# Rounds of expert-row work placed at other points of the VectorE, TensorE and ScalarE programs

**Profile.** How to read it: one execution, slowest core, us unless ns; L and a number is a source line. 1 busy time by engine, 2 the same in 40 slices (tenths; PEclk the granted TensorE clock), 3 DMA queues, 4 the chain that set the end, 5 groups by cost and what they waited for, 6 DMA issues and landing times.

```text
span 2443.9 us, 23368 instructions
## 1 busy us (share of the span) xinstructions
PE 1713.0 (70%) x7234; PEld 1187.0 (49%) x7234; DVE 1600.5 (65%) x3441; ACT 379.3 (16%) x982; POOL 1123.6 (46%) x1124
## 2 busy tenths in 40 slices
PE   6999878999896803686557566865757776255556
PEld 5887767888684802363226334623623652011112
DVE  3328533620225499969976686799579689977774
ACT  1012501100012102211011221111122111000001
POOL 1001100200000056766775576576557667777773
PEclk9889989999896956898789788977978898678888
DMA  8646635965341678999999999999999999999996
GB/s 289 209 138 226 197 95 188 377 233 154 92 133 35 199 254 307 384 408 409 406 379 396 399 352 405 409 398 343 410 363 369 409 409 369 373 409 410 409 409 253
DMA packets 210158, 757.93 MB, mean 310 GB/s; under 512 B 23036, under 2 KB 26248, under 8 KB 209800
## 3 DMA queue, kind: packets, MB, share of 16 engines
q0 software_dynamic: 161280, 587.27, 62.5%
q1 hardware_dynamic: 48344, 167.35, 19.5%
q10 hardware_dynamic: 432, 2.03, 0.2%
HBM read 755.50 MB, written 1.07 MB: 310 GB/s over the span
## 4 chain that ended last, share of the span: by engine, by line
PE 32%; DVE 31%; DMA 15%; POOL 12%; issue 8%; ACT 2%; DVEq 0%; POOLq 0%; ACTq 0%; SPq 0%
PE psL L450 24%; POOL W L441 12%; DVE W L943 9%; DMA W<-experts_v,crow 8%; DVE Z L873 6%; DMA W<-experts_u,crow 5%; PE psO L450 3%; PE psS L450 2%; PE psT L450 1%; DMA wring<-weights 1%; DVE bias L879 1%; DVE N L873 1%; DVE Sb L873 1%; DVE bias L1363 1%; DVE Z L879 1%
## 5 line engine op out<-in xcount | busy, mean ns | idle before, releaser
L450 PE MATMUL psL<-W,con 128*128 128x512 f32 x1024 | 598.9, 726 | 324.7 <-DMA W<-experts_v,crow 282.5
L441 POOL DMA_INDIRECT W<-experts_u,crow x512 | 539.0, 1053 | 574.5 <-DVE crow L876 359.8
L943 DVE SCALAR_TENSOR_TENSOR W<-W,psL 128x1024 f32<-128x1024 f32 x512 | 608.2, 1217 | 179.4 <-DMA W<-experts_u,crow 177.5
L441 POOL DMA_INDIRECT W<-experts_v,crow x512 | 533.6, 1042 | 260.9 <-issue 138.8
L450 PEld LDWEIGHTS psL<-W,con 128*128 128x128 f32 x1024 | 212.9, 225 | 660.1 <-issue 569.5
L450 PE MATMUL psL<-N,wring 128*128 128x256 f32 x1744 | 400.0, 391 | 22.5 <-DVE N L873 12.5
L450 PEld LDWEIGHTS psL<-N,wring 128*128 128x128 f32 x1744 | 339.0, 196 | 76.4 <-issue 11.4
L873 DVE SCALAR_TENSOR_TENSOR Z<-W,crow,Z 128x1024 f32<-128x1024 f32 x252 | 323.2, 1283 | 51.9 <-DMA W<-experts_v,crow 45.9
L425 POOL DMA_DIRECT2D W<-ada x96 | 50.9, 531 | 454.5 <-DVE W L1073 453.7
L1471 ACT ACTIVATE con<-con,crow 128x128 f32<-128x128 f32 x256 | 97.7, 395 | 584.4 <-PE psL L450 317.7
L450 PE MATMUL psO<-N,wring 128*128 128x128 f32 x928 | 126.3, 294 | 64.3 <-DVE N L876 51.5
(11 more groups left out here) (208 smaller groups left out, 1575.2 us busy)
## 6 DMA issues: line engine op xcount, KB each, us to landing
wring<-weights SPq DMA_DIRECT2D x311, 512.0 KB, 5.4
W<-ada POOLq DMA_DIRECT2D x96, 512.0 KB, 5.5
W<-experts_u,crow POOLq DMA_INDIRECT x512, 6.7
W<-experts_v,crow POOLq DMA_INDIRECT x512, 6.7
W<-rel_rows SPq DMA_DIRECT2D x1, 1536.0 KB, 9.0
X<-x_dram ACTq DMA_DIRECT2D x1, 1024.0 KB, 6.1
out<-N SPq DMA_DIRECT2D x1, 1024.0 KB, 3.9
W<-rel_rows SPq DMA_DIRECT2D x1, 768.0 KB, 4.9
```

The source lines that it names most:

```text
L441: pool.indirect_dma_start(W[:, slot * D:(slot + 1) * D], None, experts_u if kind == "u" else experts_v, bass.IndirectOffsetOnAxis(ap=idx[: ...
L450: return pe.matmul(o, l, r, start=first, stop=last)
L943: dve.scalar_tensor_tensor(out=row, in0=row, scalar=1.0, in1=hps, op0=ALU.mult, op1=ALU.mult, accum_out=dots[:, col:col + 1]).then_inc(row ...
```

**Old kernel.**

| what | before |
|---|---|
| time, median of 3 runs | 2446.27 us (2444.91 to 2447.28) |
| profiled execution, its own time | 2445.57 us |
| profiled execution, its span | 2443.9 us |
| busy: TensorE / VectorE / ScalarE / GpSimd | 1713.0 / 1600.5 / 379.3 / 1123.6 us |
| mean granted clock of TensorE | 0.852 of full speed |
| chain that ended last: PE / DVE / DMA / POOL / issue | 32% / 31% / 15% / 12% / 8% |
| queue of the row gathers | 587.27 MB, 62.5% of 16 engines' span |
| queue of the weights | 167.35 MB, 19.5% |

**Computes.**

```python
def peer_ffn(h, w_q, sub_keys, u, v):          # 8 heads, top 16 of 128 x 128 experts
    q = (ht @ w_q).reshape(T, PEER_HEADS, 2, PEER_QDIM // 2)
    s = jnp.einsum('thpd,pnd->thpn', q, sub_keys)
    top_s, top_i = lax.top_k(s, PEER_TOPK)
    cand_s = top_s[:, :, 0, :, None] + top_s[:, :, 1, None, :]
    ...
    best_s, best_j = lax.top_k(cand_s.reshape(T, PEER_HEADS, -1), PEER_TOPK)
    experts = jnp.take_along_axis(cand_i.reshape(T, PEER_HEADS, -1), best_j, axis=-1)
    gates = jax.nn.softmax(best_s, axis=-1)
    def chunk(args):                            # 128 expert rows of u and of v per token
        xc, ec, gc = args
        act = jax.nn.gelu(jnp.einsum('cd,ced->ce', xc, u[ec]))
        return jnp.einsum('ce,ced->cd', gc.astype(xc.dtype) * act, v[ec])
...
for layer in range(DEPTH_2):
    h = rmsnorm(x, norm_mix[layer]) * (1.0 + sc1) + sh1
    y = even_mixer(h, ...) if layer % 2 == 0 else odd_mixer(h, ...)
    x = x + g1 * y
    h = rmsnorm(x, norm_ffn[layer]) * (1.0 + sc2) + sh2
    x = x + g2 * peer_ffn(h, w_q[layer], sub_keys[layer], u[layer], v[layer])
return rmsnorm(x, norm_final)
```

**Patch.** The total of 32 rounds for a tile stays, and so does every instruction's work; what changes is where the rounds stand. `BETWEEN`, one round of the next tile, is put ahead of the closing add of a tile; `AT_NORM` makes one round at the odd layer's norm two; `AT_OIN` makes the six rounds beside the odd input projection four; `AT_GATE` makes one round at the forget gates two; `AT_DIFF` is a new round at the norm of the differential attention, for the even tile that has a row stream running. `BESIDE` holds, for each tile, the rounds ahead of the first search, in it and in the second search. On TensorE the two rounds beside the output projections now stand behind units 3 and 7, where they stood ahead of units 0 and 4.

```diff
--- before.py
+++ after.py
@@ -368,7 +368,11 @@
                 "odd0": jobs[32:40], "odd1": jobs[40:48]}
 
 
-        BESIDE = {(0, 0): (0, 0, 3), (0, 1): (2, 6, 8), (1, 0): (2, 5, 6), (1, 1): (2, 5, 6)}
+        BESIDE = {(0, 0): (0, 0, 3), (0, 1): (3, 6, 7), (1, 0): (3, 4, 5), (1, 1): (3, 4, 5)}
+
+
+
+        BETWEEN, AT_NORM, AT_OIN, AT_GATE, AT_DIFF = 1, 2, 4, 2, 1
 
 
         FIRST = {(0, 0): 3, (0, 1): 0, (1, 0): 0, (1, 1): 0}
@@ -792,8 +796,9 @@
                 pe.wait_ge(od_sq, T + 1)
                 pe.wait_ge(o_copied, 24 + 8 * T)
                 mm(psO[:, 0:512], C("mean128", P), N[:, 0:512]).then_inc(od_ss, 1)
+                rows(AT_DIFF)
                 pe.wait_ge(od_ready, T + 1)
-                project_beside(f"eout{T}", lambda k: toks(AT, k, T), lambda j: j % 4 == 0, lambda j: 0)
+                project_beside(f"eout{T}", lambda k: toks(AT, k, T), lambda j: 0, lambda j: j % 4 == 3)
                 peer(0, T, NORM[f"even{T}"])
 
             def peer(l, T, norm):
@@ -822,6 +827,8 @@
                 rows(NROUND)
                 begin(l * NT + T)
                 rows(FIRST[l, T])
+                if (l, T) != (0, 0):
+                    rows(BETWEEN)
 
             def peer_out(l, T):
 
@@ -834,18 +841,18 @@
                 peer_out(0, T)
                 norm = NORM[f"odd{T} mix"]
                 norm_sum(norm, T)
-                rows(1)
+                rows(AT_NORM)
                 pe.wait_ge(n_ready, norm + 1)
-                project_beside(f"oin{T}", lambda k: toks(N, k, T), lambda j: 0, lambda j: spread(6, j, 25))
+                project_beside(f"oin{T}", lambda k: toks(N, k, T), lambda j: 0, lambda j: spread(AT_OIN, j, 25))
                 pe.wait_ge(out_taken, OUT0[f"oin{T}"] + 25)
                 for q in range(2):
                     turn([(psT[:, a * P:(a + 1) * P], toks(Z, OV + q * 4 + a, T)) for a in range(4)])
-                rows(1)
+                rows(AT_GATE)
                 pe.wait_ge(f_ready, T + 1)
                 pe.wait_ge(turn_taken, turns[0])
                 attention(f"odd{T}")
                 pe.wait_ge(o_copied, 40 + 8 * T)
-                project_beside(f"oout{T}", lambda k: toks(AT, k, T), lambda j: j % 4 == 0, lambda j: 0)
+                project_beside(f"oout{T}", lambda k: toks(AT, k, T), lambda j: 0, lambda j: j % 4 == 3)
                 peer(1, T, NORM[f"odd{T}"])
 
             even(0)
@@ -953,13 +960,15 @@
                             stream["last"] = count
                     stream["done"] = r + 1
 
-            def rows_end():
+            def rows_end(then=None):
 
                 t = stream["tile"]
-                if t is None:
-                    return
                 rows(NROUND)
-                dve.wait_ge(row_dve, stream["last"])
+                last = stream["last"]
+                if then is not None:
+                    begin(then)
+                    rows(BETWEEN)
+                dve.wait_ge(row_dve, last)
                 dve.wait_ge(row_pe, (t + 1) * V_PE)
                 a_ = acc[t % NT].rearrange("p (b n) -> p b n", b=2)
                 tt(a_, pacc, a_, ALU.add).then_inc(acc_taken, 1)
@@ -1315,8 +1325,7 @@
                 link(tt(gt, gt, tiny[:, 0:8][:, :, None].to_broadcast([P, 8, 16]), ALU.mult))
 
                 if (l, T) != (0, 0):
-                    rows_end()
-                    begin(l * NT + T)
+                    rows_end(then=l * NT + T)
 
             def search(l, T, half, rounds_):
 
@@ -1410,9 +1419,9 @@
 
             def odd(T):
                 peer_out(0, T)
-                rows(1)
+                rows(AT_NORM)
                 norm(NORM[f"odd{T} mix"], lambda k: amul[:, 2 * KC + k:2 * KC + k + 1], shift=48, T=T)
-                rows(6)
+                rows(AT_OIN)
                 turns[0] += 2
 
                 dve.wait_ge(out_taken, OUT0[f"oin{T}"] + 25)
@@ -1685,17 +1695,18 @@
                 attention(f"even{T}")
                 act.wait_ge(o_copied, 24 + 8 * T)
                 f(N[:, 0:512].rearrange("p (c s) -> p c s", c=4), tile_of(AT, 4, 4, T), ACT.Square).then_inc(od_sq, 1)
+                rows(AT_DIFF)
                 act.wait_ge(od_rv, T + 1)
                 f(rstd[:, 0:512], rstd[:, 0:512], ACT.Sqrt).then_inc(od_rstd, 1)
                 peer(0, T, NORM[f"even{T}"], f"eout{T}")
 
             def odd(T):
                 turns[0] += 2
-                norm(NORM[f"odd{T} mix"], [(turn_taken, TURNS_PEER[0, T])] * KC, T, after=1)
+                norm(NORM[f"odd{T} mix"], [(turn_taken, TURNS_PEER[0, T])] * KC, T, after=AT_NORM)
                 for j in range(25):
                     act.wait_ge(unit_done, UNIT0[f"oin{T}"] + j + 1)
                     f(toks(Z, j, T), beside[j % 2][:, 0:P], ACT.Copy).then_inc(out_taken, 1)
-                    rows(spread(6, j, 25))
+                    rows(spread(AT_OIN, j, 25))
                 for q in range(2):
                     turn_take(VT[:, T * D + q * 512:T * D + (q + 1) * 512], psT[:])
 
```

**Predicted.** The prediction took expert-row transfers at 409 GB/s plus their holes as the bound. Gains of 12 us at tile ends and 7 us in searches, less 1 us for the later closing add, made -18 us: 2428 us, range 2408 to 2447.

**After the run.** About level: a run takes 0.17% more time than it did.

| | before | after |
|---|---|---|
| time, median of 34 runs each | 2444.15 us (2440.76 to 2450.88) | 2448.86 us (2443.42 to 2452.32) |
| ratio | | 1.0017, 95% interval 1.0012 to 1.0023 |
| profiled execution, its span | 2443.9 us | 2444.6 us |
| mean granted clock of TensorE | 0.852 | 0.839 |

The kernel became 0.17% slower, 4.2 us. That is a small loss, but its interval is clear of 1, where a gain of 18 us was forecast. The profiled execution of the changed kernel is among its quick ones and that of the kernel before lies above its median, so the traces show only a part of the 4.2 us.

The account below looks back on a forecast made before the run.

Parts of the forecast that it names:

- The round ahead of a tile's closing add: At tile ends, a round freed before the add lets transfers go on: three quarters of 16.1 us of holes, 12 us.
- The rounds ahead of the searches: In the searches, an extra round ahead covers VectorE's two waits for ScalarE, 13.8 us; about half counts, 7 us.
- The frame of the prediction: From the first expert rows to the end, time is the transfer time at 409 GB/s plus the holes in it.
- only missing ring places make the holes: In the row stream, transfers fall below 409 GB/s only where busy VectorE frees ring places too slowly; no separate size.
- Attention was to keep its holes: Under attention, holes stay, as 334 GB/s in one stretch, since its eight rounds are unchanged; no gain counted.
- The strongest way to slower: At odd norms and gates, added rounds meet an empty ring, delaying attention: 2456 us; over 0.2% slower had chance 0.12.

**Why the prediction was wrong.**

The forecast was 2428 us with a range of 2408 to 2447; 2448.86 us was measured, against 2444.15 for before. The main cause: the rounds of expert rows were moved to points where VectorE had no wait that held up the transfers. The round ahead of a tile's closing add was to bring 12 us; put in alone, the kernel took 4.6 us more. The rounds ahead of the searches were to bring 7 us; with those of the odd tiles alone it took 5.4 us more. The first of these rounds takes about as long of VectorE as the transfers it frees last; why each placing loses on top of that is only partly known.

The frame of the prediction held: from the first expert row on, the time is the transfer time at 409 GB/s plus the holes in it, the time in which the transfers ran below that. Over the stretch from 900 to 2400 us the holes come to 81.8 us before and 83.3 us after, with spans of 2443.9 and 2444.6 us; when an input of one operation was changed they came to 66.0 and 120.7 us with spans of 2421.5 and 2485.1 us.

- **The step that failed first: a round ahead of the closing add was priced by what it gives and not by what it takes.** The prediction said that this round lets 10 us of transfers go on, took three quarters of 16.1 us of holes as won, and charged 1 us for the later add, as the round was to fill a wait. The 10 us are right: 8 transfers of 1.28 us. But there was no wait to fill: VectorE did not wait ahead of the add, and its two waits of 1.21 us behind it stayed. The round takes 9.1 us of VectorE (1679.54 to 1688.68 us), the add came 10.9 us later, and the turned sums and the norm stand behind it unshortened. GpSimd waited 11.5 us for VectorE's ring places around the second tile's end before, and 11.6 us after. With this round alone put in, taken from a search, the kernel was 4.6 us slower (0.19%, 0.09 to 0.28).

- **The second step: a wait removed where it did not bind.** Seven microseconds were to come from VectorE's waits for ScalarE in the searches, on the guess that VectorE sets the pace for half of them. With three rounds ahead of the first search of the odd tiles and five in the second search, for two and six, 12.1 of the 17.8 us of such waits from 850 us on were gone, and the kernel was 5.4 us slower (0.22%, 0.13 to 0.31). The round that covered the wait was taken from within the second search. That this search then frees too few places is the likeliest reason: GpSimd's wait for VectorE's places right behind it grew from 4.7 to 8.5 us at the second tile's end and from 4.7 to 7.2 us at the third's. It is argued from these waits and not isolated.

- **A premise that was wrong, though the forecast did not miss by it: that only missing ring places make the holes.** Under the first odd attention GpSimd had places; its gaps were 0.30 us. Its own pace bound the transfers: its gathers start 1.24 us apart at best, hardly quicker than the 1.28 us that a transfer takes, and one that starts early in a VectorE operation with two SBUF inputs takes up to 1.99 us for 0.94. When VectorE's v rows took their second input from PSUM, which leaves their sum out of the output, they took 1278 ns for 1283 each, the kernel became 18.6 us faster (0.76%, 0.59 to 0.93), and the stretch under the first odd attention moved 390 GB/s for 356. When the u rows took theirs from SBUF, with nothing left out and 1223 ns for 1217 each, it became 31 us slower (1.26%, 1.02 to 1.51). Gathers above 1.8 us were 58 before and 42 after the change: placing rounds elsewhere leaves most of them. The Trainium skill, "SBUF — State Buffer", section "Who interferes with whom", says that a VectorE instruction with two SBUF inputs contends with a GpSimd instruction that reads SBUF. The two runs agree: the gather reads its indices from SBUF, and 117 of the 230 gathers that started within a v row of two SBUF inputs lasted over 1.2 us, but none of the 224 once one of these inputs was in PSUM.

- **Attention was to keep its holes,** since its rounds stay. It did, with 10.6 and 13.1 us before and 9.9 and 11.7 us after, but in the first of the two stretches not for want of ring places, as just said.

- **Odd norm, projection and gates.** The strongest way to slower was that added rounds there meet an empty ring and hold up what follows, for 2456 us. That did not happen. Alone these edits made the kernel 2.4 us faster (0.10%, 0.01 to 0.19). From 1730 to 1810 us, beside that work, the transfers ran at 408 to 410 GB/s before and at 407 to 411 with these edits, and VectorE traded 16.4 us of wait for u rows for 14.7 us of wait for ScalarE's copies.

- **The even tile** had no term of its own. Its round at the differential norm, its rounds in the searches and TensorE's later rounds beside its output projection alone cost 2.4 us (0.10%, 0.01 to 0.19). TensorE's later rounds beside the odd output projection were run only together with the rest.

TensorE's granted clock is not the cause. Over the runs its mean was 0.846 before and 0.841 in the change, and among the changed kernel's own runs 0.01 less went with 1.1 us more, which makes an estimate of 0.6 us of the 4.2. With the rounds ahead of the odd searches alone the clock was 0.846 as before, and the kernel 5.4 us slower.

How the loss adds up is only partly known. The round ahead of the add cost 4.6 us alone, the rounds ahead of the odd searches 5.4, the even tile's 2.4, and the odd mixer's gave 2.4. Their sum, 10.0 us, is not the 4.2 us of the whole, so they overlap; the change without the first of them was still 3.4 us slower than before. What they share in the traces is more time without transfers from the searches to the end of the second and third tile: 23.0 us before, 28.6 us in the change, 27.1 and 27.6 us with the first and the second alone, from one trace each. One piece of it was seen in full: GpSimd stood 5.5 us for TensorE's five ring places, because the next gate product stood behind a piece of the search. With one round less ahead of the second search the wait was 1.4 us, but the time stayed at 2448.73 us, as others grew. How each part's loss divides among such stalls is left open.

**What to carry to other kernels.**

Moving work of an engine into its "idle time" gains only at a point where it waits and where that wait holds up the bound resource. Before moving, look for the bracket of the wait at the very instruction that the work is put ahead of, charge the work's full length to what stands behind it, and ask what will be missing at the place that it is taken from. When transfers fall short, look at the queue that issues them before the ring: gaps of its own fixed size mean that it is the bound, and long issues can come from what another engine reads. Here one operand in another memory moved the time by 18.6 us, in a kernel that leaves a sum out, and all the placing of rounds by 4.2 us.

**What the runs showed of the hardware.**

- A gather of 128 rows of 4 KB occupied GpSimd for 0.94 us with 0.30 us to the next, 1.24 us in all; its transfer took 1.28 us at 409 GB/s. The margin is 3%.
- A gather that started within a VectorE operation of 128x1024 f32 with two SBUF inputs lasted about as long as if it had started near the end of that operation: 1.93 us for most that started 0.2 us into it, about 1.09 us for those 1.0 us into it. One that started 0.2 us ahead of it lasted 0.94 us. With one of the inputs in PSUM all that started within the operation stayed under 1.2 us, and the operation itself took the same time, 1278 and 1283 ns.
- How much this costs depends on when the gathers start. Where VectorE waited for each transfer, from 2140 us on, v rows with two SBUF inputs stood as densely as under the first odd attention, 55 in 260 us for 15 in 80, but nearly all gathers that met one started 0.2 us ahead of it or 1.0 us into it. They were lengthened by 9 us in 260 us there, against 10 us in 80, and transfers held 409 GB/s.
